# Start of a two-layer diffusion-transformer kernel: the first scales computed with the weights moving, two low parts ahead of the modulation, the decay tables beside the k blocks

## The diff under test

`first_scales` swaps its operands: the two condition columns are loaded as weights, and 256 columns of `scale_w` move per matmul, which gives the scales as two rows per part. ScalarE copies these rows to SBUF and TensorE transposes them back into columns. The small constants (`vec`, `ident`) and the loads of x and ctx now follow `scale_w` on ScalarE's DMA queue. The first two weight blocks have no ada block behind them, and both low parts are made ahead of the modulation. Rotary tables and distances are loaded after the scales are there. The decay tables of head 0 are made in the background of the k blocks, and the rotation of head 0 no longer waits for them.

```diff
@@ Schedule._build
-        self.trickle.extend((0, b) for c in ADA_REST for b in range(KD * c, KD * c + KD))
...
                 if h == 0 and at == 0:
                     self._late(pair)
+                    self.trickle.extend((0, b) for c in ADA_REST for b in range(KD * c, KD * c + KD))
@@ TensorE
         def first_scales():
+            wide = D // SCALE_PARTS
+            T.wait_ge(s["silu_cond"], 1)
+            for i in range(SCALE_PARTS):
+                T.wait_ge(s[f"loaded_scale_w{i}"], 16)
+                for k in range(KD):
+                    mm = matmul(banks[4 + i][0:2, 0:wide].rearrange("p (b c) -> p b c", c=P),
+                                cond_cols[:, k, :], scale_w[:, 2 * i:2 * i + 2, k * P:(k + 1) * P],
+                                start=k == 0, stop=k == KD - 1)
+                mm.then_inc(s["scale_rows"], 1)
+            T.wait_ge(s["loaded_constants"], 32)
             for b in range(KD):
-                T.wait_ge(s[f"loaded_scale_w{b * SCALE_PARTS // KD}"], 16)
-                T.wait_ge(s["silu_cond"], 1)
-                for k in range(KD):
-                    mm = matmul(banks[4][:, 2 * b:2 * b + 2], scale_w[:, b, k * P:(k + 1) * P], cond_cols[:, k, :],
-                                start=k == 0, stop=k == KD - 1)
+                T.wait_ge(s["scale_rows_copied"], b // 2 + 1)
+                mm = transpose(banks[3][:, 2 * b:2 * b + 2], tmp[0:2, b // 4, b % 4 * P:(b % 4 + 1) * P], ident[0:2, 0:2])
             mm.then_inc(s["scales"], 1)
...
@@ ScalarE
         def retention():
-            at_once(decay_tables(0))
+            wide = D // SCALE_PARTS
+            for i in range(SCALE_PARTS):
+                if i == 3:
+                    split_block()
+                A.wait_ge(s["scale_rows"], i + 1)
+                activation(tmp[0:2, i // 2, i % 2 * wide:(i % 2 + 1) * wide],
+                           banks[4 + i][0:2, 0:wide], ACT.Copy).then_inc(s["scale_rows_copied"], 1)
             split_block()
             at_once(modulate(LAT))
...
+                        bg.append(decay_tables(0))
...
         nc.scalar.dma_start(cond_cols[:, :, :], a["cond_cols"]).then_inc(s["loaded_cond_cols"], 16)
-        nc.scalar.dma_start(vec[:, :], a["vec"]).then_inc(s["loaded_constants"], 16)
-        nc.scalar.dma_start(ident[:, :], a["ident"]).then_inc(s["loaded_constants"], 16)
         for i in range(SCALE_PARTS):
             ...
+        nc.scalar.dma_start(vec[:, :], a["vec"]).then_inc(s["loaded_constants"], 16)
+        nc.scalar.dma_start(ident[:, :], a["ident"]).then_inc(s["loaded_constants"], 16)
+        nc.scalar.dma_start(h_lat[:, :, :], a["x"]).then_inc(s[f"loaded_x{LAT}"], 16)
+        nc.scalar.dma_start(h_ctx[:, :, :], a["ctx"]).then_inc(s[f"loaded_x{CTX}"], 16)
@@ VectorE
         def rotate(name, h, unit):
...
-            V.wait_ge(s["near_made"], 2 * h + 2)
+            if h:
+                V.wait_ge(s["near_made"], 2 * h + 2)
...
         def retention():
-            tables = decay_tables(0)
             for b in range(KD):
                 use_item()
-                if b == 0:
+                if b == 3:
                     decays()
-                next(tables, None)
-            at_once(tables)
-            finish_chunk(0, 1, banks[4][:, 0:2 * KD].rearrange("p (k g) -> p k g", g=2), s["scales"], 1)
             use_item()
+            use_item()
+            finish_chunk(0, 1, banks[3][:, 0:2 * KD].rearrange("p (k g) -> p k g", g=2), s["scales"], 1)
             at_once(modulate(LAT))
...
                         linear_late()
+                        bg.append(decay_tables(0))
@@ GpSimd
         def retention():
-            at_once(decay_tables(0))
...
                     rotate(name, h, 2 * h + i)
+                    if h == 0 and name == "ret_q":
+                        bg.append(decay_tables(0))
...
+        G.wait_ge(s["scales"], 1)
+        for dst, src in zip(rope, (a["cos"], a["sin"])):
+            dma(dst[:, :], src).then_inc(s["loaded_rope"], 16)
         for x in range(2):
             dma(decay_places(0, x)[0], ...).then_inc(s["loaded_dist"], 16)
-        for dst, src in zip(rope, (a["cos"], a["sin"])):
-            dma(dst[:, :], src).then_inc(s["loaded_rope"], 16)
@@ SyncE
-            if i == 5:
-                nc.sync.dma_start(h_lat[:, :, :], a["x"]).then_inc(s[f"loaded_x{LAT}"], 16)
-            if i == KD + 1:
-                nc.sync.dma_start(h_ctx[:, :, :], a["ctx"]).then_inc(s[f"loaded_x{CTX}"], 16)
```

More of the change, by code:

```diff
@@ L668, in first_scales @@
         def first_scales():
-            for b in range(KD):
-                T.wait_ge(s[f"loaded_scale_w{b * SCALE_PARTS // KD}"], 16)
-                T.wait_ge(s["silu_cond"], 1)
-                for k in range(KD):
-                    mm = matmul(banks[4][:, 2 * b:2 * b + 2], scale_w[:, b, k * P:(k + 1) * P], cond_cols[:, k, :],
-                                start=k == 0, stop=k == KD - 1)
+            wide = D // SCALE_PARTS
[8 more added lines that the diff above has]
+            T.wait_ge(s["loaded_constants"], 32)
+            for b in range(KD):
+                T.wait_ge(s["scale_rows_copied"], b // 2 + 1)
+                mm = transpose(banks[3][:, 2 * b:2 * b + 2], tmp[0:2, b // 4, b % 4 * P:(b % 4 + 1) * P], ident[0:2, 0:2])
             mm.then_inc(s["scales"], 1)
-            freed[4] = [(s["modulation"], mod_count(0, 1))]
+            for i in range(SCALE_PARTS):
+                freed[4 + i] = [(s["scale_rows_copied"], i + 1)]
+            freed[3] = [(s["modulation"], mod_count(0, 1))]
         def ret_scores(h):
@@ L2146, in rotate @@
             G.wait_ge(s["loaded_rope"], 32)
-            G.wait_ge(s["near_made"], 2 * h + 2)
+            if h:
+                G.wait_ge(s["near_made"], 2 * h + 2)
             G.wait_ge(s["x_lo"], X_BASE["mod", CTX] + KD)
```

## The program it belongs to

```python
cond_lat = jax.nn.silu(c)[:, None, :]
cond_ctx = jax.nn.silu(c_ctx)[None, None, :]
for i in range(DEPTH):
    m_lat = jnp.split(cond_lat @ ada_w[i] + ada_b[i], 6, axis=-1)
    m_ctx = jnp.split(cond_ctx @ ada_w[i] + ada_b[i], 6, axis=-1)
    a_lat = h_lat * (1 + m_lat[1]) + m_lat[0]     # 512 latent tokens, "lat"
    a_ctx = h_ctx * (1 + m_ctx[1]) + m_ctx[0]     # 256 context tokens, "ctx"
    # layer 0, retention: q, k, v, gate = a @ w_in, four heads;
    # q and k of lat get a rotary embedding; scores are multiplied by decay tables
    ...
```

## The kernel as it stood

| | |
|---|---|
| median of three runs | 3153.71 us (3153.0 to 3156.11) |
| profiled execution, its own time | 3155.95 us |
| its span | 3154.7 us |
| TensorE busy | 2992.0 us (95%) |
| VectorE busy | 1458.9 us (46%) |
| ScalarE busy | 1014.0 us (32%) |
| GpSimd busy | 310.5 us (10%) |
| HBM traffic over the span | 88 GB/s |

### Profiler output for the unedited kernel

One profiled execution on the slowest core, in us unless ns is written; L12 is line 12 of the kernel. 1 busy time (PEld: TensorE's weight loads), 2 busy tenths in 40 slices (PEclk: granted clock), 3 DMA queues, 4 the chain that ended last, 5 costly groups with the idle time before them and its releaser, 6 DMA issues.

```text
span 3154.7 us, 36994 instructions
## 1 busy us (share of the span) xinstructions
PE 2992.0 (95%) x15120; PEld 2405.6 (76%) x15120; DVE 1458.9 (46%) x2164; ACT 1014.0 (32%) x1653; POOL 310.5 (10%) x395
## 2 busy tenths in 40 slices
PE   6999999998899999979999899998988999999998
PEld 5878787785688888868877588885766678878886
DVE  6547242324655554245555433335554543343333
ACT  2232222222521221245554422223363443232222
POOL 1210010102400000042330200002000000000000
PEclk9999999999899999989999999999998999999999
DMA  6324221111244442111211244322221223323332
GB/s 228 117 70 146 64 60 50 41 51 51 86 121 132 129 125 87 57 55 51 59 51 47 63 135 130 97 87 74 77 61 60 63 82 97 100 86 95 95 99 67
DMA packets 82265, 271.98 MB, mean 86 GB/s; under 512 B 11439, under 2 KB 14809, under 8 KB 81440
## 3 DMA queue, kind: packets, MB, share of 16 engines
q1 hardware_dynamic: 73296, 248.55, 26.0%
q0 software_dynamic: 7280, 16.68, 1.9%
q10 hardware_dynamic: 1520, 4.38, 0.4%
HBM read 267.36 MB, written 8.95 MB: 88 GB/s over the span
## 4 chain that ended last, share of the span: by engine, by line
PE 86%; DVE 6%; ACT 5%; issue 1%; DMA 1%; POOL 0%; ACTq 0%; DVEq 0%
PE bank L583 25%; PE bank L584 24%; PE bank L586 21%; PE bank L588 3%; PE bank L714 3%; PE bank L792 2%; PE bank L647 2%; PE bank L782 1%; PE bank L673 1%; PE bank L688 1%; PE bank L689 1%; DVE x_lat_lo L1509 1%; DVE small L1780 1%; PE bank L810 1%; DVE w_lo L1453 1%
## 5 line engine op out<-in xcount | busy, mean ns | idle before, releaser
L583 PE MATMUL bank<-x_lat_hi,w_hi 128*128 128x512 f32 x2112 | 863.6, 409 | 36.1 <-DVE x_lat_lo L1509 27.3
L584 PE MATMUL bank<-x_lat_lo,w_hi 128*128 128x512 f32 x2112 | 831.0, 393 | 0.0
L1453 DVE TENSOR_TENSOR w_lo<-w_raw,w_hi 128x1024 fp32r<-128x1024 f32 (+3 forms) x410 | 480.5, 1173 | 632.8 <-ACT w_hi L984 631.8
L586 PE MATMUL bank<-x_lat_hi,w_lo 128*128 128x512 f32 x1848 | 727.3, 394 | 0.0
L984 ACT ACTIVATE w_hi<-w_raw 128x1024 fp32r<-128x1024 f32 (+3 forms) x410 | 400.8, 978 | 507.9 <-PE bank L588 445.0
L583 PEld LDWEIGHTS bank<-x_lat_hi,w_hi 128*128 128x128 f32 x2112 | 400.7, 190 | 162.8 <-issue 59.0
L584 PEld LDWEIGHTS bank<-x_lat_lo,w_hi 128*128 128x128 f32 x2112 | 402.0, 190 | 76.5 <-issue 4.3
L586 PEld LDWEIGHTS bank<-x_lat_hi,w_lo 128*128 128x128 f32 x1848 | 351.0, 190 | 76.6
L583 PE MATMUL bank<-x_ctx_hi,w_hi 128*128 128x256 f32 x864 | 254.9, 295 | 4.1 <-ACT ret_gate L1008 2.0
L584 PE MATMUL bank<-x_ctx_lo,w_hi 128*128 128x256 f32 x864 | 245.3, 284 | 0.0
L1464 DVE CUSTOM_DVE_ANT_0 dot_out<-w_raw,cond 128x1024 bf16<-128x1024 f32 x176 | 221.7, 1260 | 17.6 <-DMA w_raw<-in_ada 14.6
(11 more groups left out here) (345 smaller groups left out, 4009.0 us busy)
## 6 DMA issues: line engine op xcount, KB each, us to landing
w_raw<-in_w SPq DMA_DIRECT2D x180, 512.0 KB, 3.6
w_raw<-in_ada SPq DMA_DIRECT2D x88, 512.0 KB, 4.4
w_raw<-in_in SPq DMA_DIRECT2D x62, 512.0 KB, 3.6
w_raw<-in_ret_in SPq DMA_DIRECT2D x48, 512.0 KB, 3.6
w_raw<-in_na_qkv SPq DMA_DIRECT2D x24, 512.0 KB, 3.6
w_raw<-in_w SPq DMA_DIRECT2D x24, 384.0 KB, 3.1
w_raw<-in_ret_out SPq DMA_DIRECT2D x32, 256.0 KB, 2.6
scale_w<-in_ada_scale ACTq DMA_DIRECT2D x4, 1024.0 KB, 21.2
```

The lines of the kernel that those rows point to most:

```text
L583: matmul(o, hi, x[0][:, k, :], start=k == 0, stop=False)
L584: matmul(o, hi, x[1][:, k, :], start=False, stop=False)
L586: matmul(o, lo, x[0][:, k, :], start=False, stop=False)
L1453: tensor_tensor(w_lo[:, slot, 0:n], w_raw[:, i % NRAW, 0:n], w_hi[:, slot, 0:n].bitcast(F32), ALU.subtract).then_inc(s["w_used"], 1)
```

## Expected

The prediction took TensorE (95% busy) to bound the kernel. A first product 13.5 to 16.5 us earlier, taken as 15, minus 3 us for the decay tables gave about 12 us: 3142 us, range 3136 to 3149.

## Measured

New time over old: 0.9972, so close to no change.

The kernel after takes 3144.95 us (median of eight, 3143.18 to 3149.27); the kernel before 3153.7 us (3152.85 to 3156.11). The ratio is 0.9972, with a 95% interval of 0.9963 to 0.9981: 8.8 us, or 0.28%, faster. The profiled execution has a span of 3146.4 us, against 3154.7. Neither is a typical one: with 3147.67 and 3155.95 us in all they stand 2.7 and 2.2 us above the medians, so a lead read from the profiles can be off by some 2 us.

What follows compares the result with a forecast made beforehand.

Steps and rivals of the forecast that it cites:

- the mechanism: At the kernel's start: TensorE bounds the kernel, so an earlier first weight product passes to the end almost whole.
- the sum: Whole kernel: 15 us from the earlier first product minus 3 us given back, about 12 us faster.
- The first product: First weight product on TensorE: starts behind the first x_lo, at 42 to 45 us, 13.5 to 16.5 us earlier.
- What set the modulation: Modulation start: about 43 us with slow scales; otherwise about 40, VectorE waiting for `vec` until about 26, then five dots.
- The scales: Scale matmuls on TensorE: begin perhaps 3 us sooner, last as long as before or, if the clock rises, end near 30.
- The give-back: Decay tables between the k blocks: they delay low parts and the rotation of k, costing 3 us.
- The prediction's row for one table: Profile row before the change: one decay table took VectorE from 14.46 to 21.8 us, with waits on ScalarE and GpSimd.

## Afterwards

### Why the prediction was right, and where its steps missed

**The main cause.** The change is 8.8 us faster (3153.7 to 3144.95 us) because the second low part, too, is made before the modulation: the first weight product no longer waits for VectorE to finish the modulation, two dot products of a block and that low part, but starts 2.1 us behind the modulation's start instead of 13.4 us. With this part alone the kernel took 0.9966 (0.9953 to 0.9979) of the kernel before; with everything but this part, 0.9992 (0.9983 to 1.0002); with the whole change, 0.9972 (0.9963 to 0.9981). TensorE is 95% busy, and the lead that the kernel after has at 100 us, 11.1 us, still stands at 740 us. So the prediction had the mechanism right, and the sum came out 3 us too high.

**The first product: right.** It was forecast at 42 to 45 us and came at 44.13, from a modulation forecast at 40 to 43 that came at 42.05.

**What set the modulation: the step that failed.** The prediction took VectorE to wait at its fourth ada block for the constants, queued behind 4 MB, until about 26 us, with the dot products of five more blocks behind it. The constants came in time: ScalarE used them at 23.08 us, and VectorE went on at 23.32, right behind its own last dot product (23.30). Four ada blocks were left, not five. With four blocks of 2.5 us and two low parts of 1.2 us behind that point the modulation would have started at about 37 us; what held it was the data: waits of 3.11 and 1.24 us for the sixth and seventh ada block, and of 0.83 us for the split of the second weight block, itself waiting for its block. That the forecast of 40 to 43 us held is in part luck, as a wait that was not there and a block too many stood for waits that were not foreseen. The DMA engines were full meanwhile: their busy share reads 1.01 to 1.04 from 11 to 27 us, in both kernels. The Trainium skill, DMA: Bandwidth & Descriptors, section on queues, rings and completion order, says that each DMA engine takes turns between the queues that have work for it. The trace agrees in so far as both queues moved data in the same stretch: from 11 to 26 us 4.67 MB on the queue of `scale_w`, 1.63 MB on that of the ada blocks. That the loads of x and ctx on the other queue slow the ada blocks is not shown: these landed after 7.9 us in the median of the first 45 us in the kernel after, and after 9.4 us in the kernel before, where x and ctx came on their own queue.

**The scales.** They were taken to start 3 us sooner and to last either as long as before or half. They started 5.0 us sooner (11.23 for 16.22) and took 15.94 us for 27.47. But this bought nothing: with the stationary form put back the scales ended at 39.0 us, were first used at 42.78, and the ratio was 0.9970, that of the whole change.

**The give-back: near in size, wrong in its way.** 3 us were allowed for the tables between the k blocks, by late low parts and a late rotation. The lead fell from 14.8 us at the first context product (57.58, against 72.36) to 11.1 at the first scores (86.47, against 97.54): 2.0 us of waiting and 1.5 us of low clock behind it. The waiting was for a bank: ScalarE, in program order, made the tables before it evicted the first k product. With the tables put back early the eviction came 7.5 us sooner, the wait was gone, and the lead was 14.7 us at 100 us. At 200 us it was 13.2 us, against 11.0 with the whole change, as the clock then fell in that run behind another wait. The lasting price of the tables is thus nearer to 2 us in these traces. The prediction's row for one table, 7.3 us of VectorE, also held four dot products; beside the k blocks the table took 4.5 us.

**Not in the sum.** In the profiled execution another 2.5 us went between 760 and 860 us. A second execution of the same kernel gained 1.2 us there, so this is chance between executions, not a cost of the change. The profiled leads at the end were 8.3 and 11.1 us, both over one execution of the kernel before that took 2.2 us more than the median. The forecast of 3142 us was 3 us low; how much of this is that clock, and where in the launch the rest goes, stays open.

### What to carry to other kernels

Find the single wait that ends last before the bounding engine starts, and move only what stands in it: here one split, one low part and two dot products moved across the modulation were worth as much as the whole change, and making the scales' matmuls 11.5 us shorter was worth nothing that could be measured, since their result was waited for by no one. Before moving work out of an idle start, see whether that start was waiting for data: the tables were free there, and cost 2 to 4 us beside the busy blocks. Look where background work stands in its engine's program: here it stood ahead of an eviction that TensorE came to wait for. An order with the tables behind the evictions was not run.

### What the runs showed of the hardware

The scales with two moving columns kept TensorE without a gap for 27.5 us and still ran at the lower clock: their weight loads took 333 ns each, as at the first products from a standstill, against 188 ns later. The clock record in the trace of the kernel before has its first entry at 64.5 us, a rise to the full level, 6 us behind the first weight product. With 256 moving columns the pace doubled after some 4 us of work: windows of the kernel after.

```profile
13.00:16.00 3.00, 3.00 (x11) 0.91 (x10) 2.82 (x5) 0.00 (x0) 0.00 (x0) 1.00 1.02 408
16.00:20.00 4.00, 4.00 (x20) 1.61 (x19) 2.99 (x6) 0.00 (x0) 0.00 (x0) 1.00 1.03 410
44.00:50.00 6.00, 5.87 (x15) 4.66 (x16) 5.80 (x11) 3.15 (x5) 0.00 (x0) 0.55 0.47 181
```

The clock column reads 1.00 in the first row, where the matmuls ran at half pace until 15.35 us (starts 0.43 us apart, 0.22 after), as it does in the kernel before from 58.5 to 64.3 us, where 14 matmuls of 512 columns took the 5.8 us; in the third it shows the lower level. In the first microseconds the durations, not the column, tell the level.

Where the clock falls differs between executions of one kernel, by 3.7 us in the stretch around the layer norm (a loss of 2.5 us, a gain of 1.2). A wait of 2 us was followed by the low level in some cases and not in others: behind the wait for `ret_k` near 77 us in both executions of the kernel after (0.52 from 80 to 83 us in the first), but not in the run with stationary scales (1.00, behind 2.1 us); behind the wait between 150 and 170 us in the four runs with one part put back or alone, but not in the kernel before (2.0 us) nor in the kernel after (2.1 and 1.9 us). Each fall cost about 1.5 us. The Trainium skill, TensorE: Matmul & The Clock Gate, section on the HAM clock gate, says that "the default state is throttled, and activity releases the throttle", and that the number of slow matmuls at a start varies from run to run. On the first point the stationary scales are an exception that three traces show: TensorE was at work for 27.5 us without a gap, and nothing was released. On the second the traces agree: of the same 48 matmuls between the first product and the first context product, 12 started at the slow pace in one execution of the kernel after, 11 in the other, and 6 in the kernel with early tables; they took 13.45, 13.30 and 12.33 us.
